# Hybrid decoder trunk: thin products in quarters of the array, and the scan's states rotated back on GpSimd

## The edit

Thin products are issued in groups whose members lie in different quarters of the array. `scan_in` takes a tuple of tiles, with the component outside and the tiles inside, (0, 1, 2, 3), (4, 5) and (6, 7), into banks 4, 5, 2, 3, 4, 5, 4, 5; banks 2 and 3 are those of feature tiles 4 to 7. The forget logits go to four column quarters (block k to quarter k % 4, each product taking 32 columns of `w_f`, 8 of them its own), are copied to SBUF by ScalarE and added by one product with a stack of four small identities (`C_HEAD`). `scan_out` takes pairs. The rotation back of Z (the former L1574) goes to GpSimd, and the states of tiles 0, 1, 4, 5 are kept in XN, the others in ZC (`state_of`), as pairs are read two by two. With XN in use, `high_out(0)` waits for `scan_out(2)`; `high_out(1)` comes ahead of it. `rest_out(0)` and `rest_out(1)` move behind the scores on VectorE, `branch_norm(0)` to behind `softmax_scale(5)`, and on ScalarE the copies of heads 0 and 1 ahead of `numerators(4)`.

```diff
+        BU_BANK = (4, 5, 2, 3, 4, 5, 4, 5)
+        def state_of(j):
+            if j // 2 % 2:
+                return ZC[:, j % 2, :]
+            return XN[:, 0, (j % 2) * 2 * T:(j % 2 + 1) * 2 * T]
...
-                def scan_in(j):
-                    if j == 0:
+                def scan_in(js):
+                    if js[0] == 0:
                         pe.wait_ge(ut_done, l + 1)
-                    if j >= 2:
-                        pe.wait_ge(rot_done, 8 * l + j - 1)
-                    r = SCH * (j % 4)
+                    else:
+                        pe.wait_ge(rot_done, 8 * l + js[0] - (2 if js[0] == 4 else 0))
                     for c, name in enumerate(("b_re", "b_im")):
-                        w = par(l, name)[r:r + SCH, (j // 4) * P:(j // 4 + 1) * P]
-                        t = nc.tensor.matmul(bank[4 + j % 2][:, c * T:(c + 1) * T], w, UT[r:r + SCH, j // 4, :],
-                                             start=True, stop=True)
-                    t.then_inc(bu_done, 1)
+                        for j in js:
+                            r = SCH * (j % 4)
+                            w = par(l, name)[r:r + SCH, (j // 4) * P:(j // 4 + 1) * P]
+                            t = nc.tensor.matmul(bank[BU_BANK[j]][:, c * T:(c + 1) * T], w, UT[r:r + SCH, j // 4, :],
+                                                 start=True, stop=True)
+                            if c:
+                                t.then_inc(bu_done, 1)
...
-                scan_in(0)
-                scan_in(1)
+                scan_in((0, 1, 2, 3))
+                wf = _off["w_f"][0]
+                for k in range(KT):
+                    g = k % 4
+                    t = nc.tensor.matmul(bank[6][32 * g:32 * g + 32, 0:T], PAR[:, l, wf + k * HEADS:wf + k * HEADS + 32],
+                                         HT[:, k, :], start=k < 4, stop=k >= 4)
+                t.then_inc(f_ps, 1)
                 rows_of((base + 1) % NSLOT, 1, bank[7][:, T:2 * T]).then_inc(slabs_used, 1)
-                wf = par(l, "w_f").rearrange("p (k h) -> p k h", k=KT)
-                for k in range(KT):
-                    t = nc.tensor.matmul(bank[6][0:HEADS, 0:T], wf[:, k, :], HT[:, k, :], start=k == 0, stop=k == KT - 1)
-                t.then_inc(f_ps, 1)
+                pe.wait_ge(f_part, l + 1)
+                nc.tensor.matmul(bank[6][0:HEADS, T:2 * T], CST[:, C_HEAD:NCONST], YS[:, 0, :], start=True, stop=True)\
+                    .then_inc(f_ps, 1)
...
+                def scan_out(p):
+                    pe.wait_ge(xs_done, 8 * l + 2 * p + 2)
...
                     for c in range(2):
+                        for j in (2 * p, 2 * p + 1):
+                            r = SCH * (j % 4)
+                            t = nc.tensor.matmul(bank[6][r:r + SCH, (j // 4) * T:(j // 4 + 1) * T], CC[:, c, j, :],
+                                                 state_of(j)[:, c * T:(c + 1) * T], start=c == 0, stop=c == 1)
...
                 feature_tile(0)
                 pool_band()
+                feature_tile(1)
+                feature_tile(2)
                 scan_out(0)
+                scan_in((4, 5))
                 pool_mix()
                 feature_tile(3)
+                feature_tile(4)
+                scan_out(1)
+                feature_tile(5)
+                if l:
+                    scan_in((6, 7))
+                branch_sum(0, (SG[:, 0, :], SG[:, 1, :]), bank[0][:, 0:T])
+                feature_tile(6)
+                if l == 0:
+                    scan_in((6, 7))
+                feature_tile(7)
+                value_slab(0)
+                scan_out(2)
                 for n in range(4):
                     scores(n)
+                scan_out(3)
                 value_slab(1)
...
+                for j in range(SJ):
+                    pool.wait_ge(z_done, 8 * l + j + 1)
+                    if j >= 2:
+                        pool.wait_ge(xs_done, 8 * l + j - 1)
+                    if j >= 4:
+                        pool.wait_ge(y_done, 8 * l + 2 * (j // 2) - 2)
+                    z = Z[:, j % 2, :].rearrange("p (c t) -> p c t", c=2)
+                    for dst, tab in ((state_of(j), COS), (ZS[:, j % 2, :], SIN)):
+                        t = nc.gpsimd.tensor_tensor(dst.rearrange("p (c t) -> p c t", c=2), z,
+                                                    tab[:, j, :].unsqueeze(1).to_broadcast([P, 2, T]), ALU.mult)
+                    t.then_inc(zr_done, 1)
```

More of the change, by code:

```diff
@@ L106 @@
 C_BAND = C_ROW + NE
-NCONST = C_BAND + NG * 3 * P
+C_HEAD = C_BAND + NG * 3 * P
+NCONST = C_HEAD + HEADS
 F32 = mybir.dt.float32
@@ L306, in build @@
         f_ps = sem("f_ps")
+        f_part = sem("f_part")
         ut_done = sem("ut_done")
@@ L635, in value_slab @@
                     for b in range(TB):
+                        if s == 0 and b:
+                            pe.wait_ge(rot_done, 8 * l + 7)
                         t = rows_of(n % NSLOT, b, bank[7 if b == 0 else 4][:, s * T:(s + 1) * T])
@@ L656, in pool_mix @@
                     t.then_inc(pl_ps, 1)
-                scan_in(2)
                 feature_tile(0)
                 pool_band()
-                if l == 0:
-                    feature_tile(1)
+                feature_tile(1)
+                feature_tile(2)
                 scan_out(0)
[L664 to L669, removed]
+                scan_in((4, 5))
                 pool_mix()
                 feature_tile(3)
-                scan_out(2)
[L673 to L686, removed]
+                feature_tile(4)
[3 more added lines that the diff above has]
+                    scan_in((6, 7))
+                pe.wait_ge(qkv_done, 6 * l + 1)
+                branch_sum(0, (SG[:, 0, :], SG[:, 1, :]), bank[0][:, 0:T])
[4 more added lines that the diff above has]
+                value_slab(0)
+                scan_out(2)
                 def scores(n):
@@ L1091, in mixer @@
                     scan_tables(0, 3)
+                act.wait_ge(f_ps, 2 * l + 1)
+                nc.scalar.copy(YS[:, 0, :], bank[6][:, 0:T]).then_inc(f_part, 1)
                 act.wait_ge(slabs_used, base + 2)
                 nc.scalar.copy(UP[:, :, :], bank[7][:, :].rearrange("p (a t) -> p a t", a=2)).then_inc(up_done, 1)
-                act.wait_ge(f_ps, l + 1)
-                nc.scalar.activation(FG[:, 0, :], bank[6][0:HEADS, 0:T], ACT.Abs, bias=par(l, "b_forget")[0:HEADS, :])\
+                act.wait_ge(f_ps, 2 * l + 2)
+                nc.scalar.activation(FG[:, 0, :], bank[6][0:HEADS, T:2 * T], ACT.Abs, bias=par(l, "b_forget")[0:HEADS, :])\
                     .then_inc(fz_a, 1)
@@ L1156, in squares_out @@
                     return nc.scalar.activation(SQ[:, 2 * m:2 * m + 2, :], MT[:, 2 * m:2 * m + 2, :], ACT.Square)
+                act.wait_ge(slabs_used, base + 5)
+                heads_out(ka[:, 0, :, :, :], bank[2], 1.0).then_inc(qkv_done, 1)
+                branch_root(0, bank[0][:, 0:T], NG * GC)
+                act.wait_ge(slabs_used, base + 6)
+                heads_out(ka[:, 1, :, :, :], bank[3], 1.0).then_inc(qkv_done, 1)
+                high_out(1)
+                act.wait_ge(y_done, 8 * l + 6)
                 high_out(0)
-                branch_root(0, bank[5][:, 0:T], NG * GC)
-                high_out(1)
                 def numerators(n):
@@ L1180, in mixer @@
                     nc.scalar.copy(V[:, n, :], bank[bk][:, :]).then_inc(qkv_done, 1)
-                act.wait_ge(ys_done, l + 1)
-                nc.scalar.activation(SG[:, :, :], YS[:, :, :], ACT.Square).then_inc(y2_done, 1)
-                numerators(4)
                 copy_head(0)
                 copy_head(1)
+                numerators(4)
                 act.wait_ge(gu_done, l + 1)
@@ L1657, in mixer @@
                 TS(FG[:, 5, :], FG[:, 4, :], -1.0, None, ALU.mult).then_inc(fz_v, 1)
-                scan_state(l, 2)
+                scan_state(l, 3)
                 for j in range(4, SJ):
                     scan_tile(l, j)
-                    scan_state(l, j - 1)
+                    if j > 4:
+                        scan_state(l, j - 1)
                 scan_state(l, SJ - 1)
-                rest_out(l, 0)
-                rest_out(l, 1)
                 for n in range(4):
                     softmax_max(l, n)
-                branch_norm(l, 0)
-                for n in range(4):
-                    softmax_scale(l, n)
                 dve.wait_ge(y_done, 8 * (l + 1))
@@ L1674, in mixer @@
                 t.then_inc(ys_done, 1)
+                rest_out(l, 0)
+                for n in range(4):
+                    softmax_scale(l, n)
                 softmax_max(l, 4)
@@ L1682, in mixer @@
                 softmax_scale(l, 5)
+                branch_norm(l, 0)
                 branch_scale(l, 0, (4, 5))
@@ L1685, in mixer @@
                 STT(MT[:, 6:8, :], SG[:, :, :], 1.0, GY[:, :, :], ALU.add, ALU.mult).then_inc(mt_ssm, 1)
+                rest_out(l, 1)
                 rest_mix(l, 0)
```

(1 more changed line is left out.)

48 lines of the change are left out of this document (20 added, 28 removed).

## The computation

```
h = rmsnorm(x); proj = h @ w_in                  # q, k, v, forget logits, pool input, scan input
log_f = log_sigmoid(proj[F_OFF:P_OFF] + b_forget)   # 8 heads
c = cumsum(log_f);  s = q k^T / 8 + c[q] - c[k];  attn = softmax(mask(s)) @ v
pool = (windowed mean - u) @ pool_w * scale
bu = einsum('blgh,gph->blgp', u, b_bar)          # 16 groups of 16 channels, 64 complex states
xs = associative_scan(x[t] = lam_bar * x[t-1] + bu[t])
y = einsum('blgp,ghp->blgh', xs, cmat).real + d * u
y = gelu(y);  ssm = y * sigmoid(y @ w_glu + b_glu)
x = x + rmsnorm(concat(rmsnorm(attn), rmsnorm(pool), rmsnorm(ssm)) @ w_out)
```

## Baseline

| what | value |
|---|---|
| median of 3 runs (lowest, highest) | 1456.95 us (1455.66, 1458.26) |
| profiled execution: time | 1455.7 us |
| profiled execution: span | 1453.9 us |
| TensorE matmuls busy | 1428.9 us, 98% |
| VectorE, ScalarE, GpSimd busy | 1233.4, 882.8, 44.3 us |
| granted TensorE clock, mean | 0.997 |
| mixer 0, first `scan_in` to end of projection | 24.6 to 128.5 us |
| mixer 1, the same | 355.3 to 458.9 us |

### Its profile

How to read it: one execution, slowest core, us unless ns; L and a number is a source line. 1 busy time by engine, 2 the same in 40 slices (tenths; PEclk the granted TensorE clock), 3 DMA queues, 4 the chain that set the end, 5 groups by cost and what they waited for, 6 DMA issues and landing times.

```text
span 1453.9 us, 17506 instructions
## 1 busy us (share of the span) xinstructions
PE 1428.9 (98%) x7040; PEld 1183.1 (81%) x7040; DVE 1233.4 (85%) x1273; ACT 882.8 (61%) x803; POOL 44.3 (3%) x51
## 2 busy tenths in 40 slices
PE   8999999999999999999999999999999999999997
PEld 6777999997777878888888888888888888888875
DVE  7976676644876899999999999999999999999997
ACT  4164434322254667777777777777777777777764
POOL 1001000002000200000000000000000000001000
PEclk9999999999999999999999999999999999999999
DMA  9334745551204799999999999999999999999991
GB/s 377 101 108 187 256 181 184 192 188 50 83 15 161 299 423 373 377 401 366 371 396 380 360 389 389 363 380 401 357 390 401 370 375 387 388 351 391 419 373 76
DMA packets 70679, 437.16 MB, mean 301 GB/s; under 512 B 7312, under 2 KB 15536, under 8 KB 20160
## 3 DMA queue, kind: packets, MB, share of 16 engines
q1 hardware_dynamic: 67616, 425.42, 76.0%
q10 hardware_dynamic: 1824, 6.36, 1.1%
q0 software_dynamic: 1152, 4.19, 0.7%
HBM read 424.90 MB, written 11.04 MB: 300 GB/s over the span
## 4 chain that ended last, share of the span: by engine, by line
PE 64%; issue 30%; DVE 2%; POOL 2%; DMA 1%; ACT 1%; SPq 0%; POOLq 0%; DVEq 0%
PE bank L902 37%; PE bank L876 18%; PE bank L552 2%; PE bank L935 1%; PE bank L559 1%; DMA y_scratch<-YE 1%; PE bank L611 1%; POOL STAT L1340 1%; POOL RSTD L1347 1%; PE bank L574 1%; PE bank L865 0%; DMA X<-x 0%; DVE RB L1587 0%; POOL YB L1382 0%; DVE WL L1855 0%
## 5 line engine op out<-in xcount | busy, mean ns | idle before, releaser
L1855 DVE TENSOR_TENSOR WL<-RING,WH 128x2048 fp32r<-128x2048 f32 x335 | 765.7, 2288 | 53.8 <-ACT WH L1253 43.6
L1253 ACT CAST WH<-RING 128x2048 fp32r<-128x2048 f32 x336 | 641.3, 1909 | 254.3 <-PE bank L902 191.9
L902 PE MATMUL bank<-WH,XGH 128*128 128x512 f32 x896 | 360.4, 402 | 0.8 <-DVE WL L1855 0.8
L902 PE MATMUL bank<-WH,XGL 128*128 128x512 f32 x896 | 350.6, 391 | 0.0
L902 PE MATMUL bank<-WL,XGH 128*128 128x512 f32 x896 | 348.8, 389 | 0.0
L902 PEld LDWEIGHTS bank<-WH,XGL 128*128 128x128 f32 x896 | 168.1, 188 | 37.3
L902 PEld LDWEIGHTS bank<-WL,XGH 128*128 128x128 f32 x896 | 168.8, 188 | 31.9
L902 PEld LDWEIGHTS bank<-WH,XGH 128*128 128x128 f32 x896 | 168.2, 188 | 32.6 <-DVE WL L1855 1.4
L876 PE MATMUL bank<-WH,ATH 128*128 128x512 f32 x448 | 138.6, 390 | 0.1
L876 PE MATMUL bank<-WL,ATH 128*128 128x512 f32 x448 | 138.3, 389 | 0.0
L876 PE MATMUL bank<-WH,ATL 128*128 128x512 f32 x448 | 138.3, 389 | 0.0
(11 more groups left out here) (267 smaller groups left out, 1456.8 us busy)
## 6 DMA issues: line engine op xcount, KB each, us to landing
RING<-w_moe SPq DMA_DIRECT2D x336, 1024.0 KB, 6.8
RING<-w_trunk SPq DMA_DIRECT2D x57, 1024.0 KB, 4.9
xg_scratch<-CST SPq DMA_DIRECT2D x8, 512.0 KB, 6.9
XT<-xg_scratch SPq DMA_DIRECT2D x7, 512.0 KB, 8.1
y_scratch<-YE ACTq DMA_DIRECT2D x7, 512.0 KB, 8.2
GB<-g_post ACTq DMA_DIRECT2D x4, 512.0 KB, 4.7
PAR<-params SPq DMA_DIRECT2D x1, 1920.0 KB, 14.0
CST<-consts SPq DMA_DIRECT2D x1, 1028.0 KB, 15.9
```

The lines of the kernel that those rows point to most:

```text
L902: t = nc.tensor.matmul(bank[u % 2][0:SLOTS, :], x_[:, kt, :], w_[:, k, :], start=kt == 0 and o == 0, stop=kt == KT - 1 and o == 2)
L1253: nc.scalar.copy(WH[:, (n - 1) % NSPLIT, :], RING[:, (BASE_MOE + n - 1) % NSLOT, :]).then_inc(wh_done, 1)
L1855: TT(WL[:, (n - 1) % NSPLIT, :], RING[:, (BASE_MOE + n - 1) % NSLOT, :], WH[:, (n - 1) % NSPLIT, :].bitcast(F32), ALU.subtract).then_inc(s ...
```

## Expected

TensorE was taken to bound both mixers up to the scores, with a VectorE, ScalarE and TensorE chain behind them. 11.0 saved less 3.1 lost gives 7.9 us per layer, 15.8 for two: 1439.9 profiled, 1441 median, range 1436.5 to 1448.

## On the chip

New time over old: 0.9912, so faster.

Before: 1456.41 us, median of 4 runs (1455.66 to 1458.26). After: 1443.91 us (1443.26 to 1444.58, 4 runs). The ratio is 0.9912 [0.9895, 0.9929], some 12.8 us; the medians are 12.5 apart. The forecast was 1441.0 in a range of 1436.5 to 1448. The profiled execution took 1443.9 us (span 1442.1), 11.8 less than the one of before.

The account below looks back on a forecast made before the run.

Parts of the forecast that it names:

- part 1: TensorE up to the scores: scan_in saves 4.2, w_f 2.0, scan_out 4.8, together 11.0 us per layer.
- Part 2: Scan on VectorE and GpSimd: rotation back as two GpSimd multiplies of 1.3 us each, hidden, with margin 1.7 us in layer 0.
- Earlier points have more: Scan before its end: more margin than there; scan_out(1) starts about 384, states 0 to 3 ready near 377.
- rival 2: VectorE's two-SBUF-input operations and GpSimd's multiplies exclude each other, VectorE wins nothing: 1443 us, up to 1446; chance 0.12.
- the place that the forecast had called tight: End of layer 0's scan: last state ready at 75.1, first softmax maximum wanted at 76.8, margin 1.7 us.
- Part 3: Behind the scores: projection's first product 2.7 us late, then 0.4 of stall; 3.1 us lost per layer.
- Chain (c): Behind the scores: branch_norm(0) precedes branch_scale(0), on which high_mix(0) waits; copy_head(4) goes from +19.2 to +21.8.
- a and b: Behind the scores: scan_out(3) delays V's copy 1.0; numerators(4) behind two head copies makes tanh, GY, glu some 1.3 later.
- The 0.4 forecast inside the projection: Output projection: rest_out(1) and later heads push squares_out(1) to about +29, project(0, (0,)) covers to +28.7; 0.4 us stall.
- Rivals 1, 3, 4 and 5: Quarters overlap only pairwise, 0.12; tail 3 us worse or 2 better, 0.06 each; GpSimd bound, 0.05; pair costs two singles, 0.03.

Follow-up runs that it names:

- e4: Changed kernel with the forget logits (w_f) again in one column range, without quarters, ScalarE copy and adding product: 1445.44 us, ratio 0.9925.
- e10: Changed kernel with scan_in's group of four split into two pairs, the second behind feature_tile(0): one run, 1444.53 us.
- e2: Changed kernel with GpSimd's two multiplies per tile replaced by memsets of the same outputs, states constant: one run, 1442.17 us.
- e6: Changed kernel with scan_out(1) moved behind feature_tile(5) in layer 0 alone: 1441.37 us, ratio 0.9892.
- e1: Changed kernel with the rotation back returned from GpSimd to VectorE, the rest kept: 1442.03 us, ratio 0.9894.
- e5: Changed kernel with branch_norm(0) moved ahead of state 7, so that it ends before the scores: 1441.25 us, ratio 0.9886.
- e3: Changed kernel with tiles outside and components inside within the groups of scan_in and scan_out: one run, 1443.73 us.
- e9: Changed kernel with branch_norm(0) ahead of state 7, scan_out(1) later in layer 0, rest_out(1) before layer 1's softmax maxima, rotation on VectorE: 1436.69 us, ratio 0.9862.
- e11: The changed kernel measured and profiled once more, nothing altered: 1443.46 us, ratio 0.9915.

## Afterwards

### Why the prediction was right, and where it failed

The sign held, the time lies in the range (1443.9 for 1441.0), and the gain came where part 1 had put it, on TensorE ahead of the scores. That GpSimd's multiplies would be hidden and would free VectorE did not hold. By the steps:

- **Part 1 (11.0 us a layer) held.** Layer 1 won 11.7. `scan_in`, `w_f` and `scan_out` took what was forecast (1.07, 1.00 and 0.52, 0.99), e4 gives `w_f` alone its 2.0, e10 gives the two added quarters a price of nothing. Of the 0.7 us above the sum, 0.6 are a term that it did not have: the feature tiles themselves took 28.3 us in layer 1, against 28.9 before, as more of them follow each other with no thin product between. Two in a row take 7.10 (360.90 to 368.01) where two between thin products took 3.65 each.
- **Part 2's price of a multiply held**, 1.27 us alone and up to 1.45 when it waits, against 1.3. That it is hidden did not.
- **The step that failed: "Earlier points have more"**, in part 2. I looked at `scan_out(1)` in layer 1 alone, where states 0 to 3 were to be ready near 377 against 384, and put rival 2's hold-up at the end of layer 0 alone. In layer 0 VectorE also makes the coefficients ahead of state 0 (L1550 to L1575), 5.4 us of work (35.14 to 40.52 in the kernel before), and most of these operations have two SBUF inputs too. By the forecast's own figures that alone would have left 1.6 us of its margin of 7. The other part is the exclusion: in layer 1 the margin was 3.0 us, as state 3 is ready at 375.0 and `scan_out(1)` starts at 378.03, where in e2, without the exclusion, it was 9.2 (366.7 to 375.89), or 7.7 less the 1.5 us for the shorter memsets:

```profile
374.59 0.41 DVE L1602 TENSOR_TENSOR SCR<-SCR 128x256 f32<-128x256 f32 x1
```

  In layer 0 state 3 is ready at 54.9 where TensorE, by its start less its wait, is at 52.8. TensorE waited for nothing between there and layer 0's scores, the place that the forecast had called tight. The cost was 2.15 us, and 3.8 in the profiled execution with the clock behind it; e6, which moves that one step, gives all of it back ahead of the scores.
- **What stood behind it is rival 2, and it is true as a mechanism.** The forecast took 10.3 us of rotations off VectorE in each mixer. In layer 0 of after, VectorE's operations with two SBUF inputs are 10.7 us longer: L1587 3.2, L1602 4.3, L1673 1.07, and the small ones at L1551 and L1552, 128x8, 2.1 (1.19 to 1.27 each instead of 0.17). So VectorE won nothing. Take the exclusion away and leave GpSimd its part (e2): no stall. Give VectorE everything (e1): 1.13 us, from the coefficients and the rotations alone. With the exclusion, the changed kernel: 2.15. The 1443 that I put on the rival is close to what was measured, but by luck, as it came from another place than the one named. The rival also counted the scans (L1593); none of them ran beside a multiply, so whether they are held up is not shown.
- **Part 3's first 2.7 us held**: 2.5 where the clock stays up (25.68 against 23.20). Chain (c) is shown by e5, which takes 1.4 of it away by moving the norm. The other 1.1 stand already at `glu`, which starts 17.05 us after the scores for 15.97 before, in the changed kernel and in e5 alike; from `glu` to the projection e5 takes 7.23 us, as before. Part 3 had 1.3 for this, by `scan_out(3)` and ScalarE's order (a and b); that these two are the cause is argued and not tried. Not in the sum: behind the 1.85 us wait the clock fell in some executions, which took 1.5 to 1.6 us, as in layer 1 of after. The 0.4 forecast inside the projection was 0.3 or less.
- **Rivals 1, 3, 4 and 5 fell**: no group of four took 2 us, the end gave back within 0.6 us of what was forecast where the clock stayed up, no multiply neared 2.5, and e3 shows that the issue order does not break the overlap.
- **The sum, corrected**: 1439.9 for the profile; plus 3.8 for layer 0's stall and its clock, 1.5 for layer 1's tail, and 1.6 after the last projection; less 0.4 for the earlier start, 1.6 that part 1 gave beyond its 11.0 (0.9 in layer 0 by e6, 0.7 in layer 1), and 0.9 that part 3 cost less than its 3.1 where the clock stayed up. That is 1443.9. So 6.9 us of losses that the forecast lacked stand against 2.9 us that it had too low or did not have; that it came as near as 4.0 is in part their cancelling.

### What to carry to other kernels

Products that use 32 rows or 32 columns of the array can be grouped on its quarters at the price of one (here 16 records in 1.07 and 1.00 us): take that part of such a change first, for it gave the whole gain here, and with the rotation on VectorE the kernel was no slower (e1, e9). Before moving an elementwise step from VectorE to GpSimd, sum what its own operations with two SBUF inputs will lose beside the moved ones; here that was 10.7 us for 10.3. And when a producer is one step behind, work out its margin at every consumer and in every layer, since the stall sat in the layer that had extra work ahead of it, not where the margin looked smallest.

### What the runs showed of the hardware

- The exclusion also strikes tiny operations, and costs them near the length of GpSimd's instruction, not a share of their own: in layer 0 of the changed kernel a 128x8 operation took 1.27 us beside a multiply of 1.27, and 0.17 us in the kernel before.

```profile
33.29 1.27 POOL L1376 TENSOR_TENSOR XN<-SCR,TRIG 128x512 f32<-128x512 f32 x1 [1.67 <-DVE SCR L1593]
33.30 1.27 DVE L1551 TENSOR_TENSOR SV<-SV 128x8 f32<-128x8 f32 x1
```

- Whether the granted clock falls behind a TensorE wait of about 2 us differs between executions of one kernel: 0.50 in the changed kernel's profile from 55 to 57 us, 1.00 in e11's. Ahead of the experts' first product it stood at 0.5 for some time in each of the profiles, the kernel before included, but not equally long. A window of e5:

```profile
457.66:460.66 3.00, 3.00 (x16) 3.00 (x15) 2.29 (x1) 3.00 (x3) 0.00 (x0) 0.50 0.98 412
```

There it lasted from about 457 to 471 us, in e9 from about 457 to 461. The stretch from the last projection's end to the experts' first product took 27.65 us in e5 and 23.10 in e9. That is more than several of the differences between the versions here, so e5, e6 and e1 are told apart by their mixers' lengths, not by their medians. What decides it in an execution stays open.
